# Recurrence and short convolution partly on ScalarE, first states through PSUM, five low parts of layer 1 on VectorE, sums later

**Profile.** One profiled execution on the slowest core, in us unless ns is written; L12 is line 12 of the kernel. 1 busy time (PEld: TensorE's weight loads), 2 busy tenths in 40 slices (PEclk: granted clock), 3 DMA queues, 4 the chain that ended last, 5 costly groups with the idle time before them and its releaser, 6 DMA issues.

```text
span 1378.7 us, 28607 instructions
## 1 busy us (share of the span) xinstructions
PE 1274.0 (92%) x12158; PEld 1006.3 (73%) x12158; DVE 832.4 (60%) x1887; ACT 415.8 (30%) x688; POOL 402.6 (29%) x189
## 2 busy tenths in 40 slices
PE   4999999998899999999999969995799999999995
PEld 2799889888789998997999968894354545455453
DVE  2499999385354444334999984776054644266346
ACT  3433474452333333234334734533100000000001
POOL 0299879600000000001899995000100000000000
PEclk9999999999999999999999999997799999999997
DMA  9776533535287775541544335278299999999971
GB/s 384 296 285 258 185 105 124 175 112 224 90 320 260 258 261 202 170 148 49 172 145 147 107 104 172 90 268 331 107 408 421 423 422 420 421 420 406 396 328 39
DMA packets 54248, 332.68 MB, mean 241 GB/s; under 512 B 6544, under 2 KB 8208, under 8 KB 36592
## 3 DMA queue, kind: packets, MB, share of 16 engines
q1 hardware_dynamic: 52928, 327.67, 61.9%
q0 software_dynamic: 1200, 3.28, 0.7%
HBM read 325.80 MB, written 5.13 MB: 240 GB/s over the span
## 4 chain that ended last, share of the span: by engine, by line
PE 63%; DVE 17%; DMA 9%; POOL 6%; ACT 2%; issue 2%; SPq 1%; DVEq 0%; POOLq 0%; ACTq 0%
PE ps L926 15%; PE ps L652 11%; PE ps L654 10%; PE ps L653 10%; PE ps L955 7%; DVE ps L1332 6%; POOL wlo L567 3%; DMA gbuf<-in_moe 3%; PE ps L696 3%; DMA raw<-in_stream 2%; DMA ada<-in_ada 2%; PE ps L719 2%; PE ps L917 2%; DVE wlo L1260 2%; POOL prod L587 2%
## 5 line engine op out<-in xcount | busy, mean ns | idle before, releaser
L652 PE MATMUL ps<-xn_hi,whi 128*128 128x320 f32 x1168 | 371.8, 318 | 23.7 <-POOL wlo L567 14.8
L654 PE MATMUL ps<-xn_hi,wlo 128*128 128x320 f32 x1168 | 363.5, 311 | 0.0
L653 PE MATMUL ps<-xn_lo,whi 128*128 128x320 f32 x1168 | 363.4, 311 | 0.0
L567 POOL TENSOR_TENSOR wlo<-raw,whi 128x1024 fp32r<-128x1024 f32 x100 | 263.2, 2653 | 89.4 <-ACT whi L990 89.2
L990 ACT ACTIVATE whi<-raw 128x1024 fp32r<-128x1024 f32 x192 | 201.9, 1058 | 206.6 <-PE ps L654 119.3
L652 PEld LDWEIGHTS ps<-xn_hi,whi 128*128 128x128 f32 x1168 | 222.0, 190 | 35.2 <-POOL wlo L567 17.8
L653 PEld LDWEIGHTS ps<-xn_lo,whi 128*128 128x128 f32 x1168 | 222.0, 190 | 1.0
L654 PEld LDWEIGHTS ps<-xn_hi,wlo 128*128 128x128 f32 x1168 | 221.7, 190 | 0.0
L1260 DVE TENSOR_TENSOR wlo<-raw,whi 128x1024 fp32r<-128x1024 f32 x92 | 112.1, 1222 | 153.5 <-ACT whi L990 153.5
L1332 DVE SCALAR_TENSOR_TENSOR ps<-upad,cols,ps 128x256 f32<-128x256 f32 x464 | 185.9, 481 | 0.0
L926 PE MATMUL ps<-gbuf,xg 128*32 128x352 f32 x1536 | 120.4, 470 | 13.7 <-DVE xg L1718 10.1
(11 more groups left out here) (274 smaller groups left out, 1642.9 us busy)
## 6 DMA issues: line engine op xcount, KB each, us to landing
raw<-in_stream SPq DMA_DIRECT2D x210, 512.0 KB, 4.1
gbuf<-in_moe SPq DMA_DIRECT2D x36, 1408.0 KB, 14.8
dbuf<-in_moe SPq DMA_DIRECT2D x36, 1408.0 KB, 15.2
ubuf<-in_moe SPq DMA_DIRECT2D x36, 1408.0 KB, 16.9
ada<-in_ada SPq DMA_DIRECT2D x24, 2048.0 KB, 8.0
out_cc<-packed SPq DMA_DIRECT2D x2, 1080.0 KB, 9.2
wrg<-in_wrg SPq DMA_DIRECT2D x2, 1024.0 KB, 20.9
cc_stage<-in_cc SPq DMA_DIRECT2D x2, 960.0 KB, 7.5
```

Source lines behind the costliest of these rows:

```text
L567: e.tensor_tensor(wlo[:, s, :], raw[:, s, :], whi[:, s, :].bitcast(F32), ALU.subtract).then_inc(lo_pool, 1)
L652: e.matmul(out, w[0], x2[0], start=start, stop=False)
L653: e.matmul(out, w[0], x2[1], start=False, stop=False)
L654: return e.matmul(out, w[1], x2[0], start=False, stop=stop)
```

**Old kernel.**

- time, median of 3 runs: 1380.58 us (1379.63 to 1383.35)
- span of the profiled execution (its own time is not listed apart): 1378.7 us
- PE busy: 1274.0 us, 92%
- DVE busy: 832.4 us, 60%
- ACT busy: 415.8 us, 30%
- POOL busy: 402.6 us, 29%
- layer 0's mixer: about 60 to 320 us
- layer 1's mixer: about 640 to 910 us
- the experts: from about 975 us on

**Reference program.**

```python
hn = rmsnorm(x, g) * (1 + sc1) + sh1
xr, yr, ga, gb, gate_a, gate_b = split(hn @ w_in)
xc = causal_depthwise_conv(xr, rc_state, width 4)
r, i = sigmoid(xc @ wa + ba), sigmoid(xc @ wx + bx)     # blocks of 64 channels
log_a = -8 * r * softplus(-lam);  a = exp(log_a)
bterm = sqrt(-expm1(2 * log_a)) * (i * xc);  bterm[:, 0] += a[:, 0] * h0
h[t] = a[t] * h[t-1] + bterm[t]
ya = (gelu(yr) * h) @ w_branch_a
v = silu(layernorm(causal_depthwise_conv(ga * sigmoid(gb), cc_state, width 31)))
yb = v @ w_branch_b + b_branch_b
x = x + (1 + g1) * ((sigmoid(gate_a) * ya + sigmoid(gate_b) * yb) @ w_out)
```

**Modification.**

- The short convolution's first tap (with the bias) is done by ScalarE, right after it has evacuated a chunk of its input and made the high part of the next chunk; VectorE does taps 1 to 3 and waits for it on a new semaphore.
- The square of the decay moves from VectorE to ScalarE. The product of the input gate and `xc` comes earlier, between taps of the wide convolution, and ScalarE waits for it before it squares into `xc`.
- The samples' first states are copied to PSUM and multiplied there. The copies of the last states move to ScalarE.
- In layer 0 the end of the modulation (`finish_mod`) stands after the low parts of `q` instead of before the decay.
- In layer 1 the low parts of chunks 20, 24, 28, 32 and 36 are made by VectorE instead of GpSimd; the last products on GpSimd come one to three chunks earlier, and sums, decay and recurrence stand at other taps of the last pairs.

```diff
@@ -61,12 +61,14 @@
 POOL_CHUNKS = BB
 
 PROD_AT = ((9, 12, 13, 15, 17, 19, 21, 23, 26, 27, 29, 31, 33, 35, 37, 38),
-           (10, 13, 15, 17, 20, 22, 24, 27, 30, 31, 33, 35, 38, 41, 43, 44))
+           (10, 13, 15, 17, 20, 22, 24, 27, 30, 31, 33, 35, 37, 38, 40, 42))
+DVE_LOW = (20, 24, 28, 32, 36)
 
 RG_AT = ({28: (0, 1), 29: (2, 3), 30: (4, 5), 31: (6, 7)}, {GA + i: (i,) for i in range(NT)})
 PLAIN = [any(c - b in (0, 1, 2, 3, BA, BA + 1, BB, BB + 1) for b in C_LAYER) or GU <= c < GU + 2
          for c in range(NCHUNK)]
-ON_POOL = [any(b <= c < b + POOL_CHUNKS for b in C_LAYER) and not PLAIN[c] for c in range(NCHUNK)]
+ON_POOL = [any(b <= c < b + POOL_CHUNKS for b in C_LAYER) and not PLAIN[c] and c - C_LAYER[1] not in DVE_LOW
+           for c in range(NCHUNK)]
 LOW_N = [sum(ON_POOL[k] == ON_POOL[c] and not PLAIN[k] for k in range(c + 1)) for c in range(NCHUNK)]
 HI_N = [sum(not PLAIN[k] for k in range(c + 1)) for c in range(NCHUNK)]
 
...
@@ -413,7 +418,7 @@
 
         STORES = 16 * 3
         PIECES = NT // 2 + 1
-        CONVS = NT * (KC + 2 * KR)
+        CONVS = NT * (KC + 2 * (KR - 1))
 
         R_SEL, R_P, R_T, R_W, R_C, R_N, R_BASE = 0, 24, 48, 64, 88, 112, 144
         R_A, R_B = 160, 352
@@ -561,7 +566,7 @@
 
                 for c in range(a, b):
                     s = c % RING
-                    if PLAIN[c]:
+                    if not ON_POOL[c]:
                         continue
                     e.wait_ge(hi_ready, HI_N[c])
                     e.tensor_tensor(wlo[:, s, :], raw[:, s, :], whi[:, s, :].bitcast(F32), ALU.subtract
@@ -1087,6 +1092,15 @@
                     e.activation(xrp[:, i, PR:PR + TP], ps[c % RING][:, 0:TP], ACT.Copy)
                     sa = xrp[:, i, PR + TP:].rearrange("p (b t) -> p b t", b=NB)[:, :, PR:PR + TS]
                     e.activation(sa, samples(ps[c % RING]), ACT.Copy).then_inc(evac_done, 1)
+                    if i == 0:
+                        e.wait_ge(spread, PIECES * (l + 1))
+                        e.wait_ge(pad_ready, 2 * (l + 1))
+                    high(c + RING)
+                    e.wait_ge(evac_done, evac_n(c))
+                    pr, sa = seg(xrp, i, PR, 0)
+                    w, b0 = col("rgw", l, i), col("rgb", l, i)
+                    e.activation(xc[:, i, 0:TP], pr, ACT.Identity, scale=w, bias=b0)
+                    e.activation(samples(xc[:, i, :]), sa, ACT.Identity, scale=w, bias=b0).then_inc(xc_first, 1)
 
                 for j in range(GB):
                     if j < XR and j % 2 == 0:
@@ -1095,7 +1109,8 @@
                         short_in(j - XR)
                     elif j >= GA:
                         evac(b + j, sga[:, j - GA, :], ACT.Sigmoid)
-                    high(b + j + RING)
+                    if not XR <= j < GA:
+                        high(b + j + RING)
                     if l == 0:
                         if j == 1:
                             ada_copy(NA)
@@ -1124,13 +1139,14 @@
                 for j in range(4):
                     for i in (2 * j, 2 * j + 1):
                         e.activation(th[:, i, :], ab[:, i, :], ACT.Tanh, scale=sp8[:, l, i:i + 1])
-                        ins = e.activation(ab[:, i, :], ab[:, i, :], ACT.Exp, scale=sp8[:, l, i:i + 1])
-                    if j == 3:
-                        ins.then_inc(rg_exp, 1)
+                        e.activation(ab[:, i, :], ab[:, i, :], ACT.Exp, scale=sp8[:, l, i:i + 1]).then_inc(rg_exp, 1)
                     evac(b + GB + j, sgb[:, j, :], ACT.Copy)
                     high(b + GB + j + RING)
                     if l == 0 and j == 1:
                         mod_copy(0, NSLICE - 1)
+                e.wait_ge(rg_in, l + 1)
+                e.wait_ge(rg_exp, (NT + 1) * l + NT)
+                e.activation(xc[:], ab[:], ACT.Square).then_inc(rg_exp, 1)
                 e.wait_ge(evac_done, evac_n(b + GB + 3))
                 e.activation(sgb[:, 0:4, :], sgb[:, 0:4, :], ACT.Sigmoid)
                 for j in range(4, 8):
@@ -1142,6 +1158,9 @@
                     evac(b + YR + j, gy[:, j, :], ACT.Gelu_apprx_tanh)
                     high(b + YR + j + RING)
 
+                e.wait_ge(scanned, l + 1)
+                e.activation(hlast[:, :, 0], xc[:, :, TP - 1], ACT.Copy)
+                e.activation(hlast[:, :, 1:], samples8(xc)[:, :, :, TS - 1], ACT.Copy).then_inc(st_ready, 1)
                 for p in range(4):
                     e.wait_ge(prod_summed, 2 * NT * l + 4 * (p + 1))
                     for i in (2 * p, 2 * p + 1):
@@ -1152,6 +1171,7 @@
                 for h in range(2):
                     e.wait_ge(q_ready, 2 * l + h + 1)
                     e.activation(q_hi[:, 4 * h:4 * h + 4, :], gy[:, 4 * h:4 * h + 4, :], ACT.Copy).then_inc(q_high, 1)
+                e.wait_ge(st_ready, 2 * l + 2)
                 for j in range(5):
                     evac(b + BA + j, xc[:, j, :], ACT.Copy)
                     high(b + BA + j + RING)
@@ -1321,15 +1341,16 @@
 
             conv_n = [0]
 
-            def tap(out, src, w, b, k, acc, lag):
+            def tap(out, src, w, b, k, acc, lag, start=None):
 
                 if k == 0:
                     if conv_n[0]:
                         e.wait_ge(conv_step, conv_n[0] - (min(lag, 2) - 1))
                     ins = e.tensor_scalar(acc, src, w, b, ALU.mult, ALU.add)
                 else:
-                    e.wait_ge(conv_step, conv_n[0] - (lag - 1))
-                    ins = e.scalar_tensor_tensor(out=out, in0=src, scalar=w, in1=acc, op0=ALU.mult, op1=ALU.add)
+                    e.wait_ge(conv_step, conv_n[0] - (min(lag, 2) - 1 if start is not None else lag - 1))
+                    ins = e.scalar_tensor_tensor(out=out, in0=src, scalar=w, in1=acc if start is None else start,
+                                                 op0=ALU.mult, op1=ALU.add)
                 ins.then_inc(conv_step, 1)
                 conv_n[0] += 1
 
@@ -1354,15 +1375,17 @@
 
             def short_pair(l, p):
 
-                e.wait_ge(evac_done, evac_n(C_LAYER[l] + XR + 2 * p + 1))
-                for k in range(KR):
+                e.wait_ge(xc_first, NT * l + 2 * p + 2)
+                for k in range(1, KR):
                     for i in (2 * p, 2 * p + 1):
                         pr, sa = seg(xrp, i, PR, k)
                         w, b = col("rgw", l, k * NT + i), col("rgb", l, i)
                         acc = ps[7][:, (i % 2) * TP:(i % 2 + 1) * TP]
-                        tap(acc if k < KR - 1 else xc[:, i, 0:TP], pr, w, b, k, acc, 4)
+                        tap(acc if k < KR - 1 else xc[:, i, 0:TP], pr, w, b, k, acc, 4,
+                            xc[:, i, 0:TP] if k == 1 else None)
                         acc = ps[6][:, i * NB * TS:(i + 1) * NB * TS].rearrange("p (b t) -> p b t", b=NB)
-                        tap(acc if k < KR - 1 else samples(xc[:, i, :]), sa, w, b, k, acc, 4)
+                        tap(acc if k < KR - 1 else samples(xc[:, i, :]), sa, w, b, k, acc, 4,
+                            samples(xc[:, i, :]) if k == 1 else None)
                 e.wait_ge(conv_step, conv_n[0])
                 e.sem_inc(xc_ready, 1)
 
@@ -1442,29 +1465,33 @@
                 make_u(0)
                 make_u(1)
                 e.wait_ge(u_made, NT * l + 2)
+                def gated():
+                    e.wait_ge(rg_sig, 2 * NT * (l + 1))
+                    e.tensor_tensor(flat(bb), flat(bb), flat(xc), ALU.mult).then_inc(rg_in, 1)
+
                 def decay():
-                    e.wait_ge(rg_exp, l + 1)
-                    link(e.tensor_tensor(flat(bb), flat(bb), flat(xc), ALU.mult))
-                    link(e.tensor_tensor(flat(xc), flat(ab), flat(ab), ALU.mult))
+                    e.wait_ge(rg_exp, (NT + 1) * (l + 1))
                     e.scalar_tensor_tensor(out=flat(th), in0=flat(xc), scalar=1.0, in1=flat(th), op0=ALU.add,
                                            op1=ALU.mult).then_inc(rg_sq, 1)
 
                 def recur():
                     e.wait_ge(rg_root, l + 1)
+                    e.wait_ge(rg_in, l + 1)
+                    h0 = ps[6][:, 0:NT * NB]
+                    h9 = ps[6][:, NT * NB:2 * NT * NB].rearrange("p (i b) -> p i b", b=NB)
+                    e.tensor_copy(h0, cv("h0", l, NT * NB)).then_inc(dve_c, 1)
+                    links[0] += 1
                     link(e.tensor_tensor(flat(bb), flat(bb), flat(th), ALU.mult))
 
                     first = lambda buf: samples8(buf)[:, :, :, 0]
-                    h9 = hlast[:, :, 1:]
-                    link(e.tensor_tensor(h9, first(ab), cv("h0", l, NT * NB).rearrange("p (i b) -> p i b", b=NB),
-                                         ALU.mult))
+                    link(e.tensor_tensor(h9, first(ab), h0.rearrange("p (i b) -> p i b", b=NB), ALU.mult))
                     link(e.tensor_tensor(first(bb), first(bb), h9, ALU.add))
                     e.memset(first(ab), 0.0).then_inc(dve_c, 1)
                     e.memset(ab[:, :, 0], 0.0).then_inc(dve_c, 1)
```

(27 more changed lines are left out.)

**Estimate beforehand.** The prediction took TensorE's idle times in both mixers (3.4 and 13.7 us) to bound the gain, not the VectorE time saved. It summed 1380.6 - 3 (layer 0) - 12 (layer 1) = 1365.6 us and predicted 1365.5 us, range 1356 to 1376 us.

**Outcome.** The edit cost 1.0% of the run time.

The changed kernel takes 1393.1 us (median of 4 runs, 1389.9 to 1403.0) against 1380.4 us of the kernel before: a ratio of 1.0103, 95% interval 1.0068 to 1.0139. It is slower, and outside the forecast range of 1356 to 1376 us. The profiled execution took 1391.2 us, its span is 1389.4 us (before 1378.7 us).

The account below looks back on a forecast made before the run.

Parts of the forecast that it names:

- The first taps, four times 1.5 us in layer 0: Layer 0's short convolution: their move off VectorE was one of three moves to bring the decay forward by some 14 us.
- Five low parts leave GpSimd: Layer 1: one of the steps toward the last low part some 5 us sooner, though most lay where GpSimd kept up.
- ScalarE stands in order at the gated product: Both mixers: ScalarE waits there and at the square before evacuating the next chunks; 4 us lost per mixer would give 1389 us.
- the bound of the gain: Both mixers: TensorE's idle time, 3.4 us at 220 to 250 us and 13.7 us at 780 to 850 us.
- I counted 12, of a bound of 13.7: Layer 1: second half of q about 10 us sooner, low part of q a further 3 us; 12 us in all.
- I counted 3: Layer 0: 3 us gained from the earlier decay, since TensorE had only a short hole there.
- the 14 us that I named: Layer 0: decay some 14 us earlier by moving the decay product, modulation and first taps; ScalarE's exponentials then set it.

**Why the prediction was wrong.**

The main cause: the change gave VectorE instructions that wait for GpSimd. These are the short convolution's second taps, which did not wait before, and five low parts, which GpSimd itself had made; and GpSimd has few breaks where they run (busy for 88% of 100 to 230 us and 92% of 690 to 850 us in the kernel before). With the short convolution's first tap put back on VectorE and the five low parts put back on GpSimd the kernel takes 1368.4 us; with the change as made 1393.1 us, so these two parts cost 25 us, more than the 11.5 us that the rest of the change wins.

- **The first taps, four times 1.5 us in layer 0, were to come off VectorE.** This step failed. The first tap did leave VectorE, but it had put its result into PSUM, and ScalarE puts it into SBUF; VectorE's second tap now reads two SBUF tensors. It took 1.28 us for a pair of tiles when GpSimd was idle, and 4.4, 8.8 and 8.1 us for the other three pairs of layer 0; there each waiting instruction ended 0.1 to 0.3 us after the end of an instruction of GpSimd. Over both layers the second taps took 36.4 us, where before the first taps had taken 14.0 us and a tap that adds to PSUM takes 12.0 us for the same 32 instructions. So 24.4 us of waiting came in for 14.0 us saved. In layer 0 this is the loss: with the taps alone put back it ended at 279.0 us instead of 288.4 us, where the kernel before has 282.0 us. The Trainium skill states it under "SBUF — State Buffer", section "Who interferes with whom": a VectorE instruction with two SBUF inputs contends with a GpSimd instruction that reads SBUF; the trace agrees (1.28 us beside an idle GpSimd, 8.8 us beside a busy one).
- **"Five low parts leave GpSimd."** I gave that a small gain and no price on VectorE. The price was the second failed step: a low part reads two SBUF tensors too, and chunk 20's took 11.9 us instead of 1.22 us. TensorE stood for 7.4 us behind it, and the granted clock was 0.66 on the mean of that window of 10 us. Layer 1 took 237.5 us with the change and 237.5 us with only the taps put back, and 223.0 us with the low parts put back as well.
- **The two costs cover each other.** With only the low parts put back the kernel took 1403.8 us and its layer 1 243.7 us, since the first of layer 1's second taps then waited 19.5 us where chunk 20's low part had waited ahead of it. The single parts can't be added: against 1368.4 us with neither, the low parts alone cost 15 us (1383.5 us), the taps alone 35 us, the two together 25 us.
- **"ScalarE stands in order at the gated product" as the strongest way to slower.** That was not it: ScalarE stands there in the kernel of 1368.4 us just as in the change. With ScalarE's square moved behind four more evacuations the kernel took 1406.5 us, 13 us more than with the change; VectorE then waited 11.7 and 14.5 us for the square.
- **ScalarE's extra work** is not needed for the loss: in a kernel without it, with all taps on VectorE and only the first one written to SBUF instead of PSUM, the time was 1411.5 us instead of 1368.4 us. In layer 0 of the changed kernel it did not hold VectorE up either: VectorE began the taps at 146.0 us, with the taps put back at 145.8 us, and was idle for 0.5 us among them in both.
- **The bound and the other steps.** I took TensorE's idle time as the bound of the gain. Without the two failed parts layer 1 takes 9.8 us less than before (I counted 12, of a bound of 13.7): there the steps fit, and the term was 2 us too large. Layer 0 ends 2.0 us sooner (I counted 3), but three profiles of the same layer 0 lie 3.7 us apart, so this term is neither shown nor refuted. The decay of layer 0 did come forward by the 14 us that I named, from 219.5 to 205.0 us, but only with the first taps back on VectorE; the rest of the change was enough for it. What the square, the state copies, the modulation and the reordered products and sums win one by one was not taken apart; together they make the kernel 0.84% faster. That this comes close to the 1365.5 us of the forecast says nothing for the forecast, whose sum held two parts that cost time.

How a late VectorE reaches TensorE: GpSimd's products wait for VectorE's sums, the low parts stand behind the products in GpSimd's order, and TensorE needs the low parts. In layer 0 a sum came at 210.4 us instead of 195.4 us and TensorE was idle for 8.4 us; with the taps and the low parts put back the sum came at 199.1 us and this hole was 1.4 us.

Open: runs with the taps alone put back fall into two groups (1379.9 to 1383.7 and 1392.3 to 1394.4 us), where the kernel before stays within 1378.0 to 1382.7 us; why was not tried, and the 15 us of the low parts carry this doubt. A first tap on ScalarE that ends in PSUM was not run either: ScalarE and VectorE would use the same PSUM bank at the same time.

**What to carry to other kernels.**

Before work moves to or from VectorE beside a busy GpSimd, look at where each operand lies: here a tap that added to PSUM took 0.48 us beside GpSimd, and the same tap with both operands in SBUF, or a first tap with input and output in SBUF, up to 19.5 us. The profile of the kernel before had the sign: two instructions on no more than 128x64, with all operands in SBUF, took over 2 us each. Don't count the saved instruction alone; count what the move does to the operands of the next one. And a wait that one part of a change removes may reappear in the instruction behind it, so put parts back together as well as one at a time.

**What was not expected of the hardware.**

- How long a VectorE instruction waited was not fixed. In layer 0 of the changed kernel the two engines took turns: the four second taps of a pair that took 8.8 us together waited for about one GpSimd instruction each, as this line of them shows (shortest, median and longest in ns):

```profile
L1352 DVE SCALAR_TENSOR_TENSOR ps<-xrp,cols,xc x4: 991/2426/3171, 153.9 to 160.2; 128x256 f32<-128x256 f32 x2, 128x64 f32<-128x64 f32 x2
```

- In layer 1 some instructions got no turn at GpSimd's next boundaries, though GpSimd began further instructions there. The low part issued at 716.0 us saw four boundaries go by and finished a microsecond after GpSimd ran dry. With the low parts put back, a single tap took 19.5 us past seven boundaries; with the taps and chunk 20's low part put back, another low part took 14.6 us. The Trainium skill, "SBUF — State Buffer", section "Summary: rules for kernel authors", has the later instruction block until the first one finishes. The taps of layer 0 agree; these three instructions waited for several of GpSimd's that began after them, and the measurement decides. What makes the difference stays open: all four pairs of second taps in layer 1 of the changed kernel took 2.6 to 3.4 us.
- Such a wait shows as busy time of the waiting instruction, not as idle time: VectorE is 10.00 us busy in the window 720 to 730 us of the changed kernel, with only seven instructions.
- Where TensorE itself needs the waiting result the stall can end by itself. With the taps and chunk 20's low part put back, TensorE was idle for 8.9 us behind chunk 24's low part, ScalarE for 12.9 us behind TensorE, and GpSimd for 12.7 us behind ScalarE's `whi`; VectorE got through 1.1 us after GpSimd had run dry.
- Tiny operations pay as well: the two instructions on 128x64 that make the samples' first states took 2.3 and 2.7 us with both operands in SBUF (kernel before, mean of both layers), and 0.29 us each with one operand in PSUM (changed kernel).
